# Two more slots in the ring of expert chunks, and SyncE's chunk loop written out

**Trace summary.** The page is one execution under the profiler, slowest core; times in us unless marked ns, Lnnn a source line. Parts: engine busy times, 40 slices in busy tenths (PEclk is TensorE's granted clock), DMA queues, the critical chain, the costliest instruction groups (busy, mean ns, idle before and its releaser), DMA issues.

```text
span 2262.6 us, 31240 instructions
## 1 busy us (share of the span) xinstructions
PE 2088.9 (92%) x12506; PEld 1355.2 (60%) x12506; DVE 491.4 (22%) x902; ACT 404.7 (18%) x512; POOL 525.0 (23%) x231
## 2 busy tenths in 40 slices
PE   6999999999999999999996899999998889899985
PEld 5878788878888888887885333333333333333342
DVE  4042103210000000032113122222222212222224
ACT  4222122222222222221222100000000000000002
POOL 2444444334444444443431000000000000000000
PEclk8999999999999999999998999999999999999998
DMA  5323332223333333335344799999999999999994
GB/s 210 96 90 98 90 100 93 84 84 95 101 93 101 93 95 100 93 93 210 121 136 190 310 418 419 418 419 418 415 415 412 416 413 409 417 408 418 417 418 195
DMA packets 94166, 544.33 MB, mean 241 GB/s; under 512 B 11632, under 2 KB 12656, under 8 KB 41968
## 3 DMA queue, kind: packets, MB, share of 16 engines
q1 hardware_dynamic: 89568, 531.67, 61.0%
q0 software_dynamic: 2304, 8.39, 1.0%
q10 hardware_dynamic: 2192, 2.75, 0.4%
HBM read 542.77 MB, written 8.39 MB: 244 GB/s over the span
## 4 chain that ended last, share of the span: by engine, by line
PE 36%; issue 32%; DMA 15%; POOL 15%; DVE 1%; SPq 0%; ACT 0%; POOLq 0%; DVEq 0%
PE ps L749 20%; DMA ring_a<-in_expert_w_dram 15%; POOL wl L365 15%; PE ps L818 3%; PE ps L819 3%; PE ps L615 2%; PE ps L617 2%; PE ps L616 2%; PE ps L684 1%; PE ps L771 1%; PE ps L769 0%; PE ps L761 0%; SPq L275 0%; DVE h L1298 0%; PE ps L676 0%
## 5 line engine op out<-in xcount | busy, mean ns | idle before, releaser
L365 POOL TENSOR_TENSOR wl<-raw,wh 128x1024 fp32r<-128x1024 f32 x208 | 504.6, 2426 | 679.7 <-ACT wh L435 504.5
L603 PE MATMUL ps<-xh,wh 128*128 128x512 f32 x1024 | 400.2, 391 | 11.7 <-ACT sg L472 5.7
L604 PE MATMUL ps<-xl,wh 128*128 128x512 f32 x1024 | 399.5, 390 | 0.0
L605 PE MATMUL ps<-xh,wl 128*128 128x512 f32 x1024 | 399.4, 390 | 0.0
L749 PE MATMUL ps<-ring_a,xg 128*32 128x512 f32 (+1 forms) x3072 | 346.0, 596 | 29.6 <-DMA ring_a<-in_expert_w_dram 27.5
L435 ACT ACTIVATE wh<-raw 128x1024 fp32r<-128x1024 f32 x160 | 169.8, 1061 | 677.3 <-PE ps L605 677.3
L749 PEld LDWEIGHTS ps<-ring_a,xg 128*32 128x32 f32 x3072 | 118.7, 110 | 225.5 <-issue 221.4
L603 PEld LDWEIGHTS ps<-xh,wh 128*128 128x128 f32 x1024 | 192.9, 188 | 53.0 <-issue 12.0
L374 POOL DMA_INDIRECT xgn<-rows,idx x16 | 16.0, 999 | 892.7 <-DVE idx L1197 867.3
L605 PEld LDWEIGHTS ps<-xh,wl 128*128 128x128 f32 x1024 | 192.9, 188 | 40.3
L604 PEld LDWEIGHTS ps<-xl,wh 128*128 128x128 f32 x1024 | 192.9, 188 | 40.0
(11 more groups left out here) (223 smaller groups left out, 1790.5 us busy)
## 6 DMA issues: line engine op xcount, KB each, us to landing
ring_a<-in_expert_w_dram SPq DMA_DIRECT2D x256, 1024.0 KB, 23.2
ring_b<-in_expert_w_dram SPq DMA_DIRECT2D x128, 1024.0 KB, 23.8
raw<-in_mixer_w_dram SPq DMA_DIRECT2D x208, 512.0 KB, 3.6
xnat<-in_x_dram SPq DMA_DIRECT2D x4, 1024.0 KB, 11.4
h<-in_x_dram SPq DMA_DIRECT2D x4, 1024.0 KB, 6.6
out_dram<-h SPq DMA_DIRECT2D x4, 1024.0 KB, 4.0
rows<-hg SPq DMA_DIRECT2D x3, 1024.0 KB, 7.5
g1bc<-in_norm_g_dram SPq DMA_DIRECT2D x1, 1024.0 KB, 8.0
```

The costliest lines, as they stand in the source:

```text
L365: nc.gpsimd.tensor_tensor(wl[:, s], raw[:, c], wh[:, s].bitcast(F32), ALU.subtract).then_inc(lo_done, 1)
L603: nc.tensor.matmul(o, whi, ah[:, k], start=(k == 0), stop=False)
L604: nc.tensor.matmul(o, whi, al[:, k], start=False, stop=False)
L605: last = nc.tensor.matmul(o, wlo, ah[:, k], start=False, stop=(k == kts - 1))
```

**Old kernel.**

| | before |
|---|---|
| median of 3 runs | 2269.13 us (2267.37 to 2271.89) |
| profiled execution, its own time | 2264.31 us |
| its span | 2262.6 us |
| TensorE (PE) busy | 2088.9 us, 92% |
| granted TensorE clock, mean | 0.98 |
| DMA, last 16 of 40 slices but the very last | 402 to 419 GB/s |

**Computes.**

```python
def reference(x, norm1_g, w_in, ..., w_gate, w_up, w_down, final_g):
    h = x
    for l in range(DEPTH):                       # DEPTH = 1
        h = h + hybrid_mixer(rmsnorm(h, norm1_g[l]), w_in[l], ...)
        h = h + hier_moe(rmsnorm(h, norm2_g[l]), router_g[l], ..., w_gate[l], w_up[l], w_down[l])
    return rmsnorm(h, final_g)

# inside hier_moe: a router picks 2 of 32 experts for each token; for a block of tokens of expert e
def expert_block(args):
    xblk, e = args
    h = jax.nn.silu(xblk @ w_gate[e]) * (xblk @ w_up[e])   # 2048 -> 512
    return h @ w_down[e]                                   # 512 -> 2048
```

**Patch.** The ring gets two more slots, in a buffer at 176 KiB that the mixer's split weights used before, so fourteen chunks are loaded ahead of the pairs. A chunk's slot goes by its running number over all pairs, g % 14, and no longer by its number in the pair, so SP's loop over the pairs is written out, with a constant slot and a constant `used` value for each of the 370 remaining chunks; the experts' numbers are still read from `order`. TensorE's waits and slots follow. `fgbc` now shares the bytes of the new slots, so its load waits for `used` to reach 189 of 192.

```diff
--- before.py
+++ after.py
@@ -22,8 +22,8 @@
 CAP = 2 * TILE
 MAX_OVER = 16
 NO_ROW = 4096
-RING_A, RING_B = 8, 4
-RING = RING_A + RING_B
+RING_A, RING_B, RING_C = 8, 4, 2
+RING = RING_A + RING_B + RING_C
 
 
 def hybrid_block(nc, x, norm1_g, mixer_w, b_gate, conv_w, ln_v_g, ln_v_b, sgu_w, sgu_b,
@@ -53,7 +53,7 @@
     DX = D // CB
     LX = 2 * KX + DX
     USED = LX
-    assert 2 * LX % RING == 0 and PAIRS % 2 == 0 and KX == KT // 4 and EK * P == CB and MB == EK
+    assert RING % 2 == 0 and LX <= RING_A + RING_B and PAIRS % 2 == 0 and KX == KT // 4 and EK * P == CB and MB == EK
 
     x_v = x[0].rearrange("(m p) d -> p m d", p=P)
     out_v = out[0].rearrange("(m p) d -> p m d", p=P)
@@ -149,10 +149,23 @@
         yh, yl = at("yh", [P, 2, CB], F32R, 160), at("yl", [P, 2, CB], F32R, 164)
         hh, sl = at("hh", [P, CB], F32, 168), at("sl", [P, CB], F32, 170)
         ht = at("ht", [P, EK, P], F32, 172)
-        fgbc = at("fgbc", [P, D], F32, 180)
+        ring_c = at("ring_c", [P, RING_C, EK, CB], F32, 176)
+        FG_SLOT = RING_A + RING_B
+        fgbc = at("fgbc", [P, D], F32, 176)
 
         def ring_place(slot):
-            return (ring_a, slot) if slot < RING_A else (ring_b, slot - RING_A)
+            if slot < RING_A:
+                return ring_a, slot
+            return (ring_b, slot - RING_A) if slot < RING_A + RING_B else (ring_c, slot - RING_A - RING_B)
+
+        CHUNKS = PAIRS * 2 * LX
+
+        def uses(slot):
+            return (CHUNKS - slot + RING - 1) // RING
+
+        def used_of(g):
+            u, c = divmod(g, 2 * LX)
+            return u * USED + c // 2 + 1
 
         rows = nc.dram_tensor("rows", [N, D], F32).ap()
         rows_v = rows.rearrange("(m p) d -> p m d", p=P)
@@ -312,27 +325,14 @@
             for c in range(RING_A, RING):
                 first_chunk(c)
 
-            def unit_chunks(u, first, last, expert):
-
-
-                for c in range(first, last):
-                    sp.wait_ge(used, u * USED + (c // 2 - RING // 2 + 1))
-                    expert_chunk(expert(c % 2) * LX + c // 2, c % RING)
-
-            def experts(u):
-                return [sp.value_load(order[0:1, bass.ds(u * 2 + ab, 1)], min_val=0, max_val=E - 1) for ab in range(2)]
-
             sp.wait_ge(pairs_ready, 1)
-            with sp.Fori(0, PAIRS - 1) as u:
-                e = experts(u)
-                unit_chunks(u, RING, 2 * LX, lambda ab: e[ab])
-                e = experts(u + 1)
-                unit_chunks(u + 1, 0, RING, lambda ab: e[ab])
-            e = [sp.value_load(order[0:1, E - 2 + ab:E - 1 + ab], min_val=0, max_val=E - 1) for ab in range(2)]
-            for c in range(RING, 2 * LX):
-                sp.wait_ge(used, (PAIRS - 1) * USED + c // 2 - RING // 2 + 1)
-                expert_chunk(e[c % 2] * LX + c // 2, c % RING)
-            sp.wait_ge(sel_ready, 1)
+            for g in range(RING, CHUNKS):
+                u, c = divmod(g, 2 * LX)
+                if u and c == 0:
+                    e = [sp.value_load(order[0:1, u * 2 + ab:u * 2 + ab + 1], min_val=0, max_val=E - 1) for ab in range(2)]
+                sp.wait_ge(used, used_of(g - RING))
+                expert_chunk((e[c % 2] if u else c % 2) * LX + c // 2, g % RING)
+            sp.wait_ge(used, used_of(FG_SLOT + (uses(FG_SLOT) - 1) * RING))
             sp.dma_start(fgbc[:], final_g.partition_broadcast(P).rearrange("p o d -> p (o d)")).then_inc(fg_in, 16)
             sp.wait_ge(table_ready, 1)
             n_over = sp.value_load(over_n[0:1, 0:1], min_val=0, max_val=MAX_OVER - 1)
@@ -341,9 +341,9 @@
                     with sp.If(i < n_over):
 
                         e = sp.value_load(over_e[0:1, bass.ds(i, 1)], min_val=0, max_val=E - 1)
+                        sp.wait_ge(used, (i + PAIRS) * USED)
                         for l in range(LX):
-                            sp.wait_ge(used, (i + PAIRS) * USED + (l - RING // 2 + 1))
-                            expert_chunk(e * LX + l, 2 * l % RING)
+                            expert_chunk(e * LX + l, l)
             for m in range(NT):
                 sp.wait_ge(out_ready, m + 1)
                 sp.dma_start(out_v[:, m], h[:, m]).then_inc(stored, 16)
@@ -740,9 +740,9 @@
 
             SHARED, SECOND, FIRST_LOW, FIRST_HIGH = (slice(k * TILE, (k + 1) * TILE) for k in range(4))
 
-            def pair_product(bank, lhs, l, j, s, first, end):
-
-                part, a = ring_place(2 * l % RING)
+            def pair_product(bank, lhs, u, l, j, s, first, end):
+
+                part, a = ring_place((u * 2 * LX + 2 * l) % RING)
                 for tile, w in ((FIRST_LOW, part[:, a, j]), (FIRST_HIGH, part[:, a, j]),
                                 (SHARED, part[:, bass.ds(s + a, 1), j].rearrange("p o n -> p (o n)")),
                                 (SECOND, part[:, a + 1, j])):
@@ -771,21 +771,28 @@
                     last = nc.tensor.matmul(ps[:, 7, 0:5], self_[:, n], wc[:, n], start=(n == 0), stop=(n == NT - 1))
                 last.then_inc(seltr_done, 1)
 
-            def landed(u, c):
-                pe.wait_ge(ring_in[c % RING], u * (2 * LX // RING * 16) + (c // RING + 1) * 16)
+            def landed(u, l):
+
+                for g in (u * 2 * LX + 2 * l, u * 2 * LX + 2 * l + 1):
+                    pe.wait_ge(ring_in[g % RING], (g // RING + 1) * 16)
+
+            def landed_over(u, l):
+
+                pe.wait_ge(ring_in[l], u * 16 + (uses(l) - PAIRS + 1) * 16)
 
             def gate_up(u, p, l, s=None):
 
-                landed(u, 2 * l)
                 if s is not None:
-                    landed(u, 2 * l + 1)
+                    landed(u, l)
+                else:
+                    landed_over(u, l)
                 kc = l // 2
                 for j in range(EK):
                     first, end = kc == 0 and j == 0, kc == KX - 1 and j == EK - 1
                     if s is not None:
-                        last = pair_product(l % 2, xg[p][:, EK * kc + j], l, j, s, first, end)
+                        last = pair_product(l % 2, xg[p][:, EK * kc + j], u, l, j, s, first, end)
                     else:
-                        part, a = ring_place(2 * l % RING)
+                        part, a = ring_place(l)
                         last = nc.tensor.matmul(ps[:, l % 2], xg[p][:, EK * kc + j], part[:, a, j], start=first, stop=end)
                 last.then_inc(used, 1)
 
@@ -798,15 +805,16 @@
 
             def down(u, c, s=None):
                 l = 2 * KX + c
-                landed(u, 2 * l)
                 if s is not None:
-                    landed(u, 2 * l + 1)
+                    landed(u, l)
+                else:
+                    landed_over(u, l)
                 pe.wait_ge(y_split, u * DX + (c + 1))
                 for j in range(EK):
                     if s is not None:
-                        last = pair_product(2 + c % 2, ht[:, j], l, j, s, j == 0, j == EK - 1)
+                        last = pair_product(2 + c % 2, ht[:, j], u, l, j, s, j == 0, j == EK - 1)
                     else:
-                        part, a = ring_place(2 * l % RING)
+                        part, a = ring_place(l)
                         last = nc.tensor.matmul(ps[:, 2 + c % 2], ht[:, j], part[:, a, j], start=(j == 0), stop=(j == EK - 1))
                 last.then_inc(used, 1)
 
```

**Effect.** The edit hardly moved the run time (-0.2%).

The change took 0.2% off: 2263.48 us (median of 19 executions, 2261.60 to 2267.57) against 2267.37 us (2264.61 to 2272.40) of the kernel before on the same chip, ratio 0.998, 95% interval 0.9974 to 0.9987. A second comparison on another occasion gave 2263.71 against 2269.0 us, ratio 0.9977 (0.9968 to 0.9986).

The account below looks back on a forecast made before the run. The prediction took the expert stage to be bound by the stream of chunks on the DMA engines. Two chunks in the idle hole, -5.0 us, and a slowed gather, +2.0, gave -3.0 us: 2266.1 us, range 2261.5 to 2272.0.

Parts of the forecast that it names:

- A stage bound by the stream, whose rate a deeper ring can't raise: Expert stage from 1260 us: DMA engines already full with twelve slots at 408 to 419 GB/s; more slots help only idle time.
- 5.0 us for two chunks: Idle hole from about 1243 to 1260 us: two extra chunks at 2.50 us each shorten the later stream by 5.0 us.
- 2 us lost to the gather of pair 0: Start of pair 0: its gather, about half of it beside the extra chunks, delays TensorE and the stream's restart by 2 us.
- The written-out program costs nothing: SP's written-out loop over the pairs: taken as free, since SP issues chunks over 20 us ahead of their landing.
- The rival: SP's program fetches on the last DMA engine: some 10 of about 1 us, with slower gather about 2278 us; slower, chance 0.13.
- The later load of the final gain costs nothing: Load of the final gain, moved later by the change: taken as free, 0 us in the sum.

**Why the prediction was right, and which term of it was mis-sized.**

The main cause: two more 1 MB chunks are carried while the DMA engines would stand idle, before pair 0 can start, and the stream of chunks, which bounds the expert stage, is shorter by them. From the restart of the stream (SyncE's issue of the first chunk after that idle time) to the start of TensorE's last products by a chunk it took 967.5 and 968.1 us in two executions after the change, against 972.7 and 973.2 us before, 5.15 us less in the mean. With the two chunks held back until TensorE had used the first two of the others, and the ring of fourteen kept, that stretch was 972.2 us and the gain in time was gone (ratio to the kernel before 0.9994, 0.9985 to 1.0003). With six chunks held back it was 982.4 us and the kernel was slower, ratio 1.004 (1.0027 to 1.0054).

**A stage bound by the stream, whose rate a deeper ring can't raise.** Right, to within 0.3%. The rate from 1290 to 2190 us was 416 GB/s before and 417 after, and from 1800 to 2250 us TensorE waited for chunks 23.4 us after the change and 26.0 us before. A reader can see the bound in the page before: 16 slices in a row at 408 to 419 GB/s, while TensorE, at 80 to over 90% busy, still has waits that a chunk ends. With fourteen slots the engines moved 375.4 MB from 1290 to 2190 us and with twelve 373.6 to 374.1. That is less than the two chunks by which the deeper ring can run ahead. Where no more chunks were ready at the start, it brought the last products forward by 0.5 to 1.2 us and the median by 0.7 us, which isn't clear of noise.

**5.0 us for two chunks.** Right: 2 x 1.049 million bytes at 419 GB/s give 5.0 us, and the traces show 5.15 us against the kernel before, or 4.4 us against the ring of fourteen with the two chunks held back. Four chunks fewer ready than in the kernel before gave 9.7 us more where 10.0 us was expected.

**2 us lost to the gather of pair 0.** Right in kind, too large in size. The prediction took about half of the step between the gather alone (5.57 us) and the median beside the stream (9.6 us). It measured 6.36 and 6.23 us beside the last of the extra chunks, against 5.35 to 5.64 us in the six profiles in which no chunk moved beside it, so 0.8 us. With the two chunks moved behind the gather it took 5.35 us, and TensorE started pair 0 10.99 us after the gather's issue instead of 11.99. Why the collision cost this little isn't settled, but the trace bounds it. Alone, the gather has no packet on the DMA engines for 1.5 us after its issue. In the kernel after the chunks ran out 4.2 us after its issue, so that the two could meet for 2.7 us at most. Its first packets came at 3.0 us, 1.5 us later than alone, and packets of both queues stand side by side for the 1.2 us from there. The step to the median beside a full stream, of which the prediction took half, was too coarse a measure for so short a meeting. The Trainium skill (DMA: Bandwidth & Descriptors, Queues, rings and completion order) says that an engine takes turns between the queues that have work for it, a packet at a time. The trace agrees in so far as both queues moved packets in those 1.2 us. Why the gather's first packets came 1.5 us late stays open.

Put together for executions in which the first products of pair 0 ran at the full clock, from the gather's issue to the last products, the second execution after has 983.56 us and the two before 987.71 in the mean: 4.15 us less, which is 4.89 us less from the restart on (968.07 against 972.96) and 0.74 us more ahead of it (15.49 against 14.75). The medians say 3.9 us in one comparison and 5.3 us in the other, the ratios 0.998 and 0.9977. The forecast was 3.0 us less. The oversized term makes that 4.2 us; the rest is within the spread of the executions (the first ratio's interval, 0.9974 to 0.9987, is 2.9 to 5.9 us). The forecast time, 2266.1 us, is 2.6 us above the measured 2263.48, and 1.8 us of that lie in its starting point: the kernel before took 2269.13 us in the median of three executions and 2267.37 in that of nineteen.

**A cost that the prediction didn't name: TensorE's clock at the start of pair 0.** In the first profile after, the first 32 products took 5.16 us instead of 3.75, as the granted clock was 0.50, that is 1.2 GHz and not 2.4, up to about 1260 us, 3 us into them, and the restart, which waits for these products, came later by as much. Read against one profile before, this looks like a loss of 1.4 us by the change. It isn't one that the change always brings: the same kernel in another execution had the clock up in time and took 3.76 us, and three kernels with fourteen slots whose gather was undisturbed had 5.5 to 5.6 us. Ahead of it TensorE had been busy for 3.7 us of the 21.5 from 1230 us to the gather's landing, at a granted clock of 0.50, and when the clock comes back varies from one execution to the next. In that first profile the restart came 2.46 us later than before the change, counted from the gather's issue. That this is near the forecast 2 us is luck: 1.4 us of it are the clock. The Trainium skill (TensorE: Matmul & The Clock Gate, What's actually happening) says that the point at which the clock rises is variable from run to run for the same kernel; the two profiles of the unchanged kernel after, 5.16 and 3.76 us, agree. Of five profiles with fourteen slots four had 5.2 to 5.6 us, and all three with twelve had 3.75 or 3.76, so that an effect of the kernel on the odds isn't ruled out, and eight profiles are too few to settle it; what is shown is that it isn't always so.

**The written-out program costs nothing.** Right as far as it can be measured. Over the old ring of twelve it had a ratio of 1.0001 (0.9992 to 1.0010). The rival, that its instruction fetches would take about 10 us of the DMA engines, falls: there were 26 packets in that instruction queue instead of 18, nearly the 10 more that it counted on, but they moved 0.21 MB instead of 0.15, and no time shows for them. The interval alone would allow a cost of 1 or 2 us; in the trace that kernel took 973.44 us from the restart to the last products, against 972.69 and 973.22, and this leaves less than 1 us. The Trainium skill (Runtime: NRT & Kernel Launch, Instruction fetch mechanics) calls the cost of crossing from one block of instructions to the next mostly hidden; the measured ratio agrees.

**The later load of the final gain costs nothing.** Right: issued 13 us later than before the change, the gain of the final norm landed at 2232.3 us, and its first reader, on VectorE, began at 2246.3 us.

**What to carry to other kernels.**

Where a stage is bound by its stream of transfers, a deeper ring is worth the transfers that fit into idle time before the stage begins, at one transfer's time each (2.5 us for 1 MB here), and about 1 us at most for all that comes after. So look in the trace for a stretch without traffic ahead of the stage, count the slots that fill it, and look at what small critical transfer shares it; here its price was 0.8 us, and loading the extra chunks behind that transfer avoided it in the trace, though the median can't show it (ratio 0.9976, 0.9967 to 0.9985, against 0.998, 0.9974 to 0.9987). When a step of one or two microseconds turns on TensorE's clock after an idle stretch, look at a second execution of the same kernel before giving it to the change.

**What the runs showed that was not expected.**

With fourteen slots SP itself is held up when it issues a chunk. Its DMA instructions, min/median/max in ns, kernel before and then kernel after:

```profile
L275 SPq DMA_DIRECT2D ring_a<-in_expert_w_dram x256: 332/333/2461, 1061.1 to 2194.3; - x128
DMA to landing us min/median/max: 4.7/23.2/27.0
```

```profile
L288 SPq DMA_DIRECT2D ring_a<-in_expert_w_dram x222: 328/1946/4802, 1062.8 to 2200.5; - x111
DMA to landing us min/median/max: 4.9/26.9/31.8
```

The median instruction went from 0.333 to 1.946 us, and issue to landing from 23.2 to 26.9 us, by 3.7 us and not by the 5.0 us of two more chunks. It comes with the slots and not with the written-out program, which over a ring of twelve has a median of 0.333 us as before. At 2.50 us a chunk that is 9.3 and 10.8 chunks under way. It looks as if the queue has room for about eleven such transfers and the issuing engine waits for room beyond; that reading is argued from these two rows, and no run tried it. No cost of it shows here, where the queue is full whenever SP waits. On an engine that also computes, or issues something urgent behind the chunks, it might have one; that wasn't tried either.

The stream doesn't end at once. At the end of the stream, kernel before (stretches, as above):

```profile
2210.00:2215.00 5.00, 4.08 (x36) 1.36 (x28) 0.75 (x1) 0.00 (x0) 0.00 (x0) 1.00 1.01 419
2215.00:2220.00 5.00, 3.78 (x37) 1.10 (x40) 0.69 (x1) 0.50 (x1) 0.00 (x0) 1.00 0.81 334
2220.00:2225.00 5.00, 5.00 (x39) 2.26 (x35) 1.50 (x3) 0.69 (x2) 0.00 (x0) 1.00 0.42 175
2225.00:2230.00 5.00, 5.00 (x39) 1.88 (x38) 2.46 (x5) 0.60 (x1) 0.00 (x0) 1.00 0.19 77
```

The rate fades from 419 to 77 GB/s over 15 us, the time of about six chunks at the full rate, and the busy share of the 16 DMA engines falls with it, from 0.81 to 0.42 and 0.19. That would fit engines of which some have finished while others still have chunks to move, but no view by engine was taken, and the cause stays open. It isn't the load of the final gain, which stands behind the last chunk before the change: in the kernel after, which issues that load at 2218.2 us, the rate was already down to 208 GB/s from 2210 to 2215 us.
